# Mixer block on eight cores: the transposed c of sixteen tiles made by DMA, and a new order table

### What does this kernel compute?

```python
u = rms_norm(h, norm_in_g)
pool_x, pool_z, m_x, m_z = split(u @ w_in)          # 4 x 1024 columns
y_pool = pool_mixer(pool_x, pool_w, pool_scale) * silu(pool_z)
# mlstm branch
c = silu(centred_depthwise_conv(m_x, conv_w, conv_b))
q, k, v = headwise(c, w_q), headwise(c, w_k), headwise(m_x, w_v)
gates = concat(q, k, v) @ w_gates + b_gates
# per chunk of 128, per head, in either direction:
num = (q k^T * D) v + inter_w * (q C)
C = decay * C + sum_s ws[s] * k[s] v[s]^T           # state, 256 x 256 per head
# the branch ends in
y_m = (norm(h_fwd + h_bwd) * mh_norm_w + skip_w * c) * silu(m_z)
out = rms_norm(h + concat(y_pool, y_m) @ w_out, norm_out_g)
```

### What was edited?

For tiles 0 to 15 the steps `cT`, `cTd` and `cTa` are gone; a step `dT` on SyncE's queue transposes the tile from SBUF to SBUF. The `UU` of a block wait for the four transfers, and so do later writers of the buffers that hold c. Tiles 16 to 31 keep their steps. The order table is another one throughout: it has the sixteen `dT`, four more `warm` steps in the opening (each four matmuls that nothing reads), and other positions for most steps. The warming matmuls write to another PSUM buffer, and the load `ldpw` also waits for the last `fold`.

```diff
 ORDER = """
-... warm.3 ... warm.4 ... cT.0 mx.1.3 ... cTd.0 gc.0 cT.1 ... cTa.1 ...
+... warm.3 ... warm.4 ... warm.5 ... warm.6 ... warm.7 ... warm.8 ... dT.0 gz.0 gc.0 ... dT.1 xtr.10 ...
...
+        elif kind == "dT":
+            T = a[0]
+            sp.after("act", "conv", T // 4, 7)
+            ct_free(sp, T)
+            e.dma_start_transpose(out=k.CT[T % 4][:].rearrange("p (c q) -> p c q", q=128),
+                                  in_=k.CTB[(T // 4) % 2][:, T % 4, :, :].rearrange("p c q -> p (c q)")).then_inc(s[f"dT{T % 4}"], 16)
...
         elif kind == "ldpw":
             sp.after("pe", "aq", 1)
+            sp.after("pe", "fold", 7)
...
+def ct_turned(lane, b):
+
+    for i in range(4):
+        lane.wait_ge(f"dT{i}", 16 * (b + 1))
...
             if b >= 2:
                 act.after("pe", "gate", b - 2)
-                act.after("pe", "cT", 4 * (b - 2) + 3)
+                if b < 6:
+                    ct_turned(act, b - 2)
+                else:
+                    act.after("pe", "cT", 4 * (b - 2) + 3)
...
-                e.matmul(k.BB[:, 1, :], lhsT=k.IDB[:], rhs=k.CD[:, 0:4, :], start=True, stop=True)
+                e.matmul(k.PD[:, 1, :], lhsT=k.IDB[:], rhs=k.CD[:, 0:4, :], start=True, stop=True)
...
-            pe.after("dve", "cTd", 4 * b + 2)
-            pe.after("act", "cTa", 4 * b + 3)
+            ct_turned(pe, b)
             pe.after("dve", "vt", 4 * b + 3, 1)
```

More of the change, by code:

```diff
@@ L42 @@
 ORDER = """
[L43 to L86, removed]
@@ L87 @@
-dn.0.25.1 U.0.25.2 vrst.24 hf.25.1 B.0.25.1 vt.27.1 q.7.3 cT.26 cTd.26 X.0.25.3 U.0.25.3 conv.7.4 conv.7.5 S.0.27 B.0.26.0 X.0.26.0 hfst.23 dn.0.26.0
-conv.7.6 conv.7.7 hf.26.0 cb.0.25.2 X.0.26.1 cb.0.25.3 srst.25 gb1.7 cb.0.26.0 U.0.26.0 wld.mz.7 q.7.4 px.31.0 U.0.26.1 cb.0.26.1 vt.28.0 cb.0.26.2
-X.0.26.2 utst.7 vrst.25 hfst.24 cTa.27 gate.7 dn.0.26.1 va1.29 srst.26 wld.out.4 cT.27 U.0.26.2 q.7.5 va1.30 B.0.26.1 U.0.26.3 vt.28.1 px.31.1 gexp.7
-cb.0.26.3 X.0.26.3 vrst.26 hf.26.1 U.0.27.0 dn.0.27.0 X.0.27.0 q.7.6 hfst.25 X.0.27.1 vrst.27 vt.29.0 srst.27 q.7.7 X.0.27.2 B.0.27.0 cb.0.27.0 gz.7
@@ L91 @@
-hfst.26 px.30.0 U.0.27.1 U.0.27.2 wld.out.5 gln.7 hf.27.0 cT.28 cTd.28 gc.7 S.0.28 gx.7 cb.0.27.1 ldu.14 va1.31 cT.29 U.0.27.3 X.0.27.3 dn.0.27.1
-X.0.28.0 wld.out.6 B.0.27.1 hf.27.1 dn.0.28.0 px.30.1 U.0.28.0 X.0.28.1 wld.out.7 S.0.29 hf.28.0 cb.0.27.2 dn.0.28.1 cb.0.27.3 cTa.29 cb.0.28.0 cTd.30
-px.29.0 B.0.28.0 X.0.28.2 U.0.28.1 pz.15.0 rs.31 px.29.1 vrst.28 U.0.28.2 cb.0.28.1 vt.29.1 wld.out.8 sct.31 B.0.28.1 cT.30 hf.28.1 pz.15.1 vt.30.0
-wld.out.9 U.0.28.3 sct.30 X.0.28.3 band.15.0 hfst.27 vt.30.1 cb.0.28.2 B.0.29.0 U.0.29.0 cb.0.28.3 dn.0.29.0 pz.15.2 X.0.29.0 cb.0.29.0 cb.0.29.1
@@ L95 @@
-hf.29.0 cT.31 X.0.29.1 band.15.1 wld.out.10 U.0.29.1 B.0.29.1 cTa.31 dn.0.29.1 X.0.29.2 cb.0.29.2 px.28.0 vrst.29 U.0.29.2 S.0.30 srst.28 hf.29.1
-X.0.29.3 pz.15.3 dn.0.30.0 band.15.2 vt.31.0 hf.30.0 wld.wo2 X.0.30.0 U.0.29.3 vt.31.1 B.0.30.0 cb.0.29.3 ym.31 pz.14.0 X.0.30.1 hfst.28 cb.0.30.0
-hfst.29 mz.15.0 U.0.30.0 S.0.31 cb.0.30.1 mz.15.1 cb.0.30.2 vrst.30 U.0.30.1 dn.0.30.1 B.0.30.1 X.0.30.2 mz.15.2 hf.30.1 U.0.30.2 qst.7 cb.0.30.3
-cb.1.31.0 ldu.13 X.0.30.3 srst.29 mz.15.3 U.0.30.3 B.0.31.0 ldqv.30 dn.0.31.0 mz.14.0 cb.1.31.1 U.1.31.0 B.0.31.1 px.28.1 B.1.31.0 U.1.31.1 hf.31.0
@@ L99 @@
-X.1.31.0 dn.0.31.1 hf.31.1 dn.1.31.0 X.1.31.1 ho.31.0 mz.14.1 U.1.31.2 cb.1.31.2 cst.7 ho.31.1 vrst.31 ldqv.29 cb.1.31.3 band.15.3 sct.29 B.1.31.1
-mz.14.2 U.1.31.3 pz.14.1 ldct.29 ldx.31 cb.1.30.0 X.1.31.2 hn.31 px.27.0 dn.1.31.1 ldh.29 ho.31.2 ldh.28 ho.31.3 ldx.30 bn.31 B.1.30.0 ldqv.28
-U.1.30.0 px.27.1 X.1.31.3 cb.1.30.1 dn.1.30.0 ho.30.0 ho.30.1 ldx.29 px.26.0 srst.30 nm.31 B.1.30.1 X.1.30.0 U.1.30.1 mz.14.3 dn.1.30.1 X.1.30.1
-ho.30.2 ymt.31 ldct.28 hT.31 pz.14.2 ho.30.3 U.1.30.2 band.14.0 X.1.30.2 B.1.29.0 px.26.1 U.1.30.3 cb.1.30.2 X.1.30.3 pz.14.3 bn.30 rs.30 X.1.29.0
@@ L111 @@
-ho.26.0 outt.30 pz.12.1 band.13.3 U.1.26.1 cb.1.26.0 mz.12.1 rs.27 wo.28.0 U.1.26.2 mz.12.2 os.30 X.1.26.2 hT.27 px.23.0 ho.26.1 ymt.27 oo.28.0
-outst.29 sct.26 ldct.24 os.29 dn.1.26.1 ho.26.2 U.1.26.3 B.1.26.1 outt.29 px.23.1 ym.27 cb.1.26.1 rs.26 os.28 X.1.26.3 sct.25 ho.26.3 cb.1.26.2
-oo.28.1 bn.26 ldx.26 wo.28.1 outst.28 U.1.25.0 B.1.25.0 band.12.0 cb.1.26.3 ldh.24 X.1.25.0 nm.26 hn.26 ldqv.23 band.12.1 pz.12.2 wo.27.0 X.1.25.1
-osq.28 outt.28 oo.27.0 U.1.25.1 ldu.10 pz.12.3 X.1.25.2 dn.1.25.0 U.1.25.2 cb.1.25.0 hT.26 ldx.25 ymt.26 oo.27.1 ldh.23 ho.25.0 ho.25.1 dn.1.25.1
@@ L115 @@
-cb.1.25.1 wo.27.1 ho.25.2 cb.1.25.2 px.22.0 mz.12.3 band.12.2 cb.1.25.3 ldc.23 ho.25.3 ldct.23 X.1.25.3 oo.26.0 B.1.25.1 dn.1.24.0 osq.27 ho.24.0
-ym.26 rs.25 U.1.25.3 os.27 cb.1.24.0 ho.24.1 X.1.24.0 bn.25 wo.26.0 B.1.24.0 pz.11.0 nm.25 X.1.24.1 ldc.22 hn.25 band.12.3 U.1.24.0 mz.11.0 U.1.24.1
-dn.1.24.1 X.1.24.2 mz.11.1 ho.24.2 wo.26.1 U.1.24.2 cb.1.24.1 ym.25 cb.1.24.2 ho.24.3 B.1.24.1 oo.26.1 px.22.1 X.1.24.3 ldqv.22 cb.1.24.3 px.21.0
-ymt.25 outst.27 U.1.24.3 X.1.23.0 bn.24 dn.1.23.0 hT.25 outt.27 B.1.23.0 ldct.22 ho.23.0 ho.23.1 pz.11.1 U.1.23.0 nm.24 cb.1.23.0 mz.11.2 ldh.22
@@ L119 @@
-sct.24 px.21.1 outst.26 X.1.23.1 dn.1.23.1 ho.23.2 osq.26 hn.24 ldu.9 ldh.21 rs.24 mz.11.3 U.1.23.1 band.11.0 wo.25.0 ho.23.3 ldx.24 os.26 oo.25.0
-U.1.23.2 outt.26 ymt.24 B.1.23.1 wo.25.1 hT.24 ym.24 pz.11.2 px.20.0 ldc.21 cb.1.23.1 X.1.23.2 cb.1.23.2 osq.25 oo.25.1 X.1.23.3 ldqv.21 band.11.1
-dn.1.22.0 sct.23 U.1.23.3 ldx.23 ldct.21 X.1.22.0 pz.11.3 ldc.20 outst.25 band.11.2 bn.23 os.25 X.1.22.1 U.1.22.0 B.1.22.0 mz.10.0 ho.22.0 nm.23
-cb.1.23.3 px.20.1 hn.23 cb.1.22.0 U.1.22.1 ho.22.1 dn.1.22.1 ho.22.2 wo.24.0 outt.25 cb.1.22.1 B.1.22.1 oo.24.0 X.1.22.2 ho.22.3 ldx.22 bn.22 ldqv.20
@@ L131 @@
-ldc.17 hT.20 oo.21.0 pz.9.2 ho.19.3 ym.21 bn.19 X.1.19.3 ymt.20 osq.21 outt.22 dn.1.18.0 band.9.2 os.22 oo.21.1 X.1.18.0 U.1.19.3 ho.18.0 ldqv.17
-cb.1.19.2 cb.1.19.3 ho.18.1 cb.1.18.0 X.1.18.1 oo.20.0 wo.21.1 B.1.18.0 U.1.18.0 ldu.7 nm.19 mz.9.2 pz.9.3 rs.19 mz.9.3 ldx.19 dn.1.18.1 ho.18.2
-wo.20.0 ym.20 os.21 ho.18.3 bn.18 cb.1.18.1 U.1.18.1 band.9.3 X.1.18.2 sct.18 hn.19 ldct.17 B.1.18.1 ymt.19 oo.20.1 wo.20.1 hT.19 X.1.18.3 cb.1.18.2
-B.1.17.0 U.1.18.2 px.15.0 X.1.17.0 rs.18 outst.21 U.1.18.3 dn.1.17.0 mz.8.0 U.1.17.0 ldh.16 outt.21 px.15.1 sct.17 ym.19 osq.20 ldc.16 X.1.17.1 pz.8.0
@@ L139 @@
-outt.17 oo.16.0 pz.8.3 wo.18.1 hT.16 wo.17.0 outst.17 wo.17.1 outsth.0 osh oo.16.1 outsth.1 osq.18 osq.17 os.16 outth.0 osqh.0 outth.1 wo.16.0 wo.16.1
-osqh.1
+cd.0 xstat.0 grow.0 gdiag bdt.0 grow.1 xT.0 xdma.0 warm.3 fold.0 fold.1 xT.1 cd.1 fold.2 bdt.8 bdt.16 xstat.1 bdt.1 fold.3 warm.4 xstat.2 bdt.9 xT.2
+warm.5 bdt.17 bdt.2 bdt.10 uTa.0 bdt.18 bdt.3 cd.2 xdma.1 xdma.2 bdt.11 warm.6 fold.4 xstat.3 xn.0 wca.0 fold.5 bdt.19 xstat.4 xdma.3 bdt.4 edge.0
+wmx.0 bdt.12 bdt.20 xn.1 fold.6 xdma.4 wmx.1 bdt.5 xT.3 uTa.2 mxh.0 fold.7 uTa.4 wcp.2 mxh.1 xn.2 xT.4 wmx.2 cd.3 bdt.13 xstat.5 warm.7 bdt.21 cd.4
@@ new lines @@
+warm.8 mx.0.0 mxh.2 bdt.6 uTd.1 xn.3 bdt.14 xstat.6 bdt.22 bdt.7 mxh.3 bdt.15 bdt.23 mx.0.1 xn.4 mx.0.2 uTd.3 xdma.5 xdma.6 xstat.7 mx.0.3 bdt.24
+conv.0.0 conv.0.1 xdma.7 mx.0.4 bdt.25 wcp.3 xT.5 uTa.6 mxh.4 wmx.3 bdt.26 aq.0 foldev xT.6 xstat.8 mxh.5 bdt.27 wcd.1 xdma.8 xn.5 mx.0.5 xn.6 xdma.9
+cd.5 bdt.28 mxh.6 bdt.29 bdt.30 mx.0.6 xstat.9 conv.0.2 conv.0.3 xT.7 mx.0.7 xdma.10 aq.1 mxh.7 aqev.0 cd.6 uTd.5 uTa.8 cd.7 xT.8 xstat.10 xn.7
+conv.0.4 conv.0.5 xdma.11 mx.1.0 xn.8 wld.px.0 uTd.7 conv.0.6 conv.0.7 suf.0 gexp.0 mx.1.1 wld.px.1 gln.0 ldpw gate.0 aqev.1 xstat.11 gb1.0 xtr.9 xn.9
@@ new lines @@
+halo.1 va1.0 xn.10 mx.1.2 bdt.31 mx.1.3 mx.1.4 dT.0 gz.0 gc.0 va1.1 gx.0 va1.2 vt.0.0 conv.1.0 conv.1.1 mx.1.5 xn.11 vt.0.1 vt.1.0 mx.1.6 xstat.12
+xdma.12 vt.1.1 vt.2.0 wld.px.2 conv.1.2 conv.1.3 vt.2.1 xstat.13 vt.3.0 mx.1.7 xn.12 va1.3 vt.3.1 wld.px.3 halo.2 xn.13 pws.0 X1.0.0 gb1.1 conv.1.4
+conv.1.5 dT.1 xtr.10 conv.1.6 conv.1.7 xdma.13 xstat.14 X1.0.1 X1.0.2 UU.0.0 gate.1 gexp.1 UU.0.1 X1.0.3 UU.0.2 gln.1 suf.1 dT.2 UU.0.3 xn.14 gz.1
+mx.2.0 xstat.15 xtr.11 dT.3 mx.2.1 mx.2.2 mx.2.3 xdma.14 xtr.12 xstat.16 gx.1 xn.15 gc.1 xtr.13 conv.2.0 conv.2.1 xdma.15 mx.2.4 xn.16 wld.px.4 mx.2.5
@@ new lines @@
+xdma.16 wld.px.5 dT.4 xdma.17 dT.5 vt.4.0 dT.6 xtr.14 vt.4.1 vt.5.0 vt.5.1 wld.px.6 mx.2.6 dT.7 xstat.17 vt.6.0 xdma.18 pws.1 mx.2.7 conv.2.2 conv.2.3
+va1.4 xtr.15 va1.5 xstat.18 pws.2 vt.6.1 xtr.16 vt.7.0 wld.px.7 utst.3 vt.7.1 conv.2.4 conv.2.5 xn.17 conv.2.6 conv.2.7 xtr.17 halo.3 xn.18 xdma.19
+wld.pz.0 xdma.20 mx.3.0 mx.3.1 xtr.18 gate.2 pws.3 X1.1.0 gb1.2 va1.6 conv.3.0 conv.3.1 X1.1.1 xdma.21 va1.7 gexp.2 UU.1.0 xtr.19 mx.3.2 UU.1.1
+xstat.19 pfold.0 pfold.1 xstat.20 gln.2 UU.1.2 dT.8 dT.9 xdma.22 pfold.2 UU.1.3 pfold.3 pfold.4 suf.2 mx.3.3 X1.1.2 pfold.5 pfold.6 xn.19 va1.8 va1.9
@@ new lines @@
+va1.10 gc.2 xstat.21 gx.2 mx.3.4 dT.10 gz.2 X1.1.3 pfold.7 dT.11 wld.pz.1 pfold.8 vt.8.0 xn.20 mx.3.5 vt.8.1 vt.9.0 xdma.23 xn.21 halo.4 mx.3.6 vt.9.1
```

(19 more changed lines are left out.)

82 lines of the change are left out of this document (62 added, 20 removed).

### Where does the old version spend its time?

One profiled execution on the slowest core, in us unless ns is written; L12 is line 12 of the kernel. 1 busy time (PEld: TensorE's weight loads), 2 busy tenths in 40 slices (PEclk: granted clock), 3 DMA queues, 4 the chain that ended last, 5 costly groups with the idle time before them and its releaser, 6 DMA issues.

```text
span 693.3 us, 17321 instructions; the slowest of 8 cores (679.9 to 693.3 us)
## 1 busy us (share of the span) xinstructions
PE 646.4 (93%) x5588; PEld 416.9 (60%) x5588; DVE 437.3 (63%) x979; ACT 376.2 (54%) x668; POOL 281.8 (41%) x337
## 2 busy tenths in 40 slices
...
GB/s 247 278 63 137 238 130 141 131 186 163 101 171 211 213 206 240 214 178 189 83 174 210 141 198 101 132 184 160 206 43 160 164 178 218 95 124 126 137 62 122
DMA packets 85896, 111.88 MB, mean 161 GB/s; under 512 B 45408, under 2 KB 58848, under 8 KB 84272
## 3 DMA queue, kind: packets, MB, share of 16 engines
...
HBM read 77.02 MB, written 34.62 MB: 161 GB/s over the span
## 4 chain that ended last, share of the span: by engine, by line
PE 64%; DMA 12%; DVE 7%; issue 7%; POOL 4%; ACT 3%; SPq 1%; DVEq 0%; POOLq 0%; ACTq 0%
PE ps_mm L1572 12%; PE ps_mm L1351 12%; PE ps_mm L1529 11%; PE ps_mm L1517 6%; PE ps_mm L1374 4%; PE ps_pd L1481 3%; PE ps_bb L1468 3%; DMA sb_ut<-sb_xn 2%; DMA sb_w_out<-w_out 2%; PE ps_bb L1465 2%; DMA sb_utp<-UT_s 2%; PE ps_mm L1323 1%; PE ps_mm L1423 1%; DMA sb_scl<-bcast 1%; DMA sb_xt<-xl 1%
## 5 line engine op out<-in xcount | busy, mean ns | idle before, releaser
L1351 PE MATMUL ps_mm<-sb_ut,sb_w_mx 128*128 128x512 bf16 (+1 forms) x512 | 124.4, 389 | 5.1 <-DMA sb_ut<-sb_xn 2.3
L1212 DVE SCALAR_TENSOR_TENSOR sb_cs<-sb_cs,sb_gd,ps_pd 128x257 f32<-128x257 f32 x224 | 97.7, 478 | 44.5 <-PE ps_pd L1481 43.1
L972 ACT ACTIVATE sb_cb<-sb_cs,sb_gd 128x514 bf16<-128x514 f32 x120 | 83.6, 719 | 61.2 <-DVE sb_cs L1212 52.8
L1351 PEld LDWEIGHTS ps_mm<-sb_ut,sb_w_mx 128*128 128x128 bf16 x512 | 48.7, 100 | 61.6 <-issue 15.7
L1572 PE MATMUL ps_mm<-sb_w_out,sb_ypt 128*128 128x512 bf16 x256 | 61.7, 385 | 1.6 <-DMA sb_w_out<-w_out 1.6
L911 ACT ACTIVATE sb_mxt<-ps_mm 128x512 bf16<-128x512 f32 (+1 forms) x64 | 38.1, 596 | 45.2 <-PE ps_mm L1351 44.9
L1572 PE MATMUL ps_mm<-sb_w_out,sb_ym 128*128 128x512 bf16 x256 | 60.5, 379 | 0.2 <-POOL sb_ym L812 0.2
L1517 PE MATMUL ps_mm<-sb_w_px,sb_utp 128*128 128x512 bf16 x240 | 55.9, 379 | 1.2 <-DMA sb_utp<-UT_s 1.2
L1068 DVE SCALAR_TENSOR_TENSOR sb_xn<-sb_xt,sb_ssr,sb_g_in 128x1024 bf16<-128x1024 f32 x32 | 45.1, 1410 | 17.2 <-POOL sb_ssr L697 14.7
L1529 PE MATMUL ps_mm<-sb_utp,sb_w_pz 128*128 128x256 bf16 x448 | 53.3, 273 | 0.0
L1529 PE MATMUL ps_mm<-sb_utp,sb_w_mz 128*128 128x256 bf16 x448 | 53.3, 272 | 0.0
...
## 6 DMA issues: line engine op xcount, KB each, us to landing
...
sb_wst<-w_mx SPq DMA_DIRECT2D x4, 1024.0 KB, 14.0
...
```

What stands on the lines that cost most here:

```text
L972: e.activation(out=k.CB[T % 2][h][:, :, :], in_=k.CS[h][:, :, :], func=AF.Copy, scale=k.GD[:, T - 16, 4 * d + h:4 * d + h + 1]).then_inc(s ...
L1212: e.scalar_tensor_tensor(out=k.CS[h][:, dc, :], in0=k.CS[h][:, dc, :], scalar=scale, in1=k.PD[:, dc, 0:257], op0=ALU.mult, op1=ALU.add).th ...
L1351: op = e.matmul(ps[:, 0:n], lhsT=k.WMX[:, cc // 2, kc, (cc % 2) * 128:(cc % 2 + 1) * 128], rhs=k.UT[b % 2][:, kc, 2:2 + n], start=(kc == 0 ...
```

### What were the times without the change?

| | before |
|---|---|
| time, median of 3 runs | 693.45 us (690.77 to 697.3) |
| profiled execution, own time | 694.42 us |
| profiled execution, span of the slowest core | 693.3 us (cores 679.9 to 693.3) |
| TensorE busy | 646.4 us (93%) |
| VectorE busy | 437.3 us (63%) |
| ScalarE busy | 376.2 us (54%) |
| chain that ended last | TensorE 64%, DMA 12%, VectorE 7%, issue 7% |
| DMA, whole span | 111.88 MB, mean 161 GB/s |

### What did the forecast say?

Up to about 215 us TensorE was taken to set the pace once the start is over. From 693.45 us, less 7.2 for transposes and 1 for warming, plus 2 for transfer waits, came about 687 us, range 677 to 700 us.

### Faster or slower?

Faster: a run takes 3.3% less time than it did.

The changed kernel takes 671.93 us, the median of 4 runs (668.08 to 679.24), against 693.17 us (690.77 to 697.3) for the kernel before. The ratio is 0.9669, with a 95% interval of 0.9597 to 0.9741.

A forecast was written before the change was run, and what follows sets the result against it.

The forecast's parts named there:

- the sum: For the whole kernel: 693.45 - 7.2 - 1 + 2, or about 687 us.
- four added warming steps, 1 us: In the opening, where the clock was 0.57 from 20 to 40 us: four more warming groups gain an estimated 1 us.
- The transposes' saving, 7.2 us: Tiles 0 to 15: sixteen groups of transposing matmuls leave TensorE, 0.45 us each, 7.2 us nearly all on the path.
- I charge 2 us: State products wait for all four transfers of a block, and the input's own transposes queue with them: 2 us lost.
- counter-case: DMA engines become the limit: four blocks each stall TensorE 4 us, clock falls, about 702 us; slower by over 1% had 0.18.
- 16 issues of 1.26 us, or 20 us: SyncE's queue: sixteen added transfers hold it 20 us in some 150 us, which its waits for VectorE have room for.
- The landing time of 5.8 us: Present transfers on SyncE's queue were read as taking 5.8 us to land, 10.6 at worst.
- as feared: DMA engines were called less roomy than the queue: share 1.14 from 80 us and 0.59 from 120 us before the change.

### Why was the prediction right in direction and wrong in size?

**The main cause was left out of the sum.** The prediction read the diff as sixteen transposes moved from TensorE to the DMA engines, with an order table to suit. The table was counted only for its four added warming steps, 1 us. Measured, the table is the change: with the new order (its warming steps included) and every transpose of c still on TensorE the kernel took 675.0 us, ratio 0.9714, against 671.9 us, ratio 0.9669, for all of it. The new order takes waits away from TensorE and keeps its clock up. In the median of the eight cores TensorE waited 35.5 us over the whole span before and 20.1 us with the new order alone, and it was at the lower clock for 27.5 and for 5.9 us. With the DMA transposes added it is 25.6 and 13.8 us.

**Much of the gain lies where the prediction did not look.** The sum was made for the stretch up to 215 us, where the transposes are. With nothing changed but the order of the steps behind the last gate products, from about 308 us on, the kernel took 678.7 us, ratio 0.9775, or some 15 of the 21 us. The front with the old order behind it took 683.7 us, ratio 0.9900. The mechanism is in the main the waits of TensorE: in the median of the cores they add up to 11.7 us behind the last gates before, and to 3.8 us with the new order there (on the core that gained most, 14.7 and 2.2 us). They are many and small, on that core 3.3 us at the longest: for a reloaded input, for the state update on VectorE, for PSUM buffers that VectorE and ScalarE had not drained yet. Near its end TensorE stood still for 2.4 to 3.8 us until VectorE had added up an output, while 64 output matmuls stood behind that step in the order. A further 4.7 us are TensorE's own busy time for the same steps, in part because the clock no longer fell there; how the rest of it comes about stays open. There was a hint before the change that the prediction passed over: TensorE was busy 646.4 of 693.3 us, which leaves 47 us idle over the whole span, some 15 us of it ahead of the first gates and 7 us behind the last matmul. A diff that rewrites an order table throughout can gain at every wait of the whole span, and those have to be added up first.

**The transposes' saving, 7.2 us, was mis-sized as a net gain.** The price of the matmuls was read properly, 0.45 us per tile. But the step "I charge 2 us" for the DMA side failed. With the transposes moved to the DMA engines and the old order otherwise kept, the kernel took 717.5 us, ratio 1.0287. That is 20 us slower rather than 5 us faster. The state products waited for the transposed tiles in each of the four blocks, 18.4 us in all on the slowest core, and the clock was between 0.74 and 0.91 in the windows of the waits. This is the prediction's own counter-case (4 us per block and a falling clock, 702 us), which it held to be the unlikely one. The new table keeps most of it off: there one wait of 2.0 to 6.2 us is left on each core, at the first block, and it alone is as long as the 2 us charged or longer. What DMA transposes are worth within the new table is not resolved: the times (675.0 against 671.9 us) differ by 3 us with overlapping intervals, and the stretch from the first to the last gates differs by 4.0 us in one profiled execution of each. In the new table with the transposes on TensorE their place was chosen for the experiment and not tuned, so these differences may be too high.

**SyncE's queue had room on average, not at the moment.** The prediction took 16 issues of 1.26 us, or 20 us, as harmless since the queue waited long for VectorE. That was the median of the input's transposes; the longest of them had already held the queue for 6.5 us. In the old order the sixteen transposes of c held it for 40.0 us on the slowest core, the first two of them for 11.32 us, and the fourth was issued 21 us after the first. Each engine and queue takes its steps in the order of the list, so what stands behind a long issue is late too. The landing time of 5.8 us was read over the stores of the input as well; its transposes alone had a median of 4.6 us on that core. The Trainium skill, page "VectorE: DVE Perf Modes", section "Rules for kernel authors", advises TensorE for a 128x128 transpose where PSUM as the destination is acceptable, and the DMA crossbar otherwise. The runs here agree in the old order, where the DMA's way cost 20 us; in the new order they cannot tell the two ways apart.

**The DMA engines became fuller, as feared, and the kernel still gained there.** On core 1 from 60 to 190 us the DMA share went from 0.78 to 1.07 and packets under 512 B from 19,696 to 37,696; with the new order alone they are 0.77 and 20,752, so this rise belongs to the transposes. It was not free: between the first and the last gates TensorE waited 9.8 us (median of the cores) against 5.6 us with the new order alone. The landing of a transposed tile of c had a median of 4.8 us and a maximum of 7.9 us on core 0.

**The opening came out better than the 1 us.** The first gate products start 5.4 us earlier and the clock from 20 to 40 us rose from 0.57 to 1.00. Without the four warming steps the clock there is still 0.79 and the gates start at 60.0 us, against 62.7 us before. With the steps but the transposes on TensorE they start at 59.7 us. So some 2.7 us come with the rest of the new opening, and what the steps add is not resolved. In the timed runs leaving the steps out changed nothing that can be measured (673.4 us, ratio 0.9668).
